# Weights of the filler slots in pairs two to four of a delta-rule mixer

## The diff under test

A second table of weights is made from the first: the slot after the Gram products ("gram") weighs 4.4 instead of 3.2, and the slot after the turned values ("turn_v"), just ahead of the first level, 1.6 instead of 0.8. The sum of all weights goes from 30.8 to 32.8, so every other slot's share falls by 6%. `Front` and `Band` use the new table, and `Joined`, which serves the first pair, keeps the old one. The units, their order and the steps stay as they are.

```diff
-        W = {"gram": 3.2, "T0": 0.8, "turn_v": 0.8, "AxT": 1.0, "TxP": 1.6, "X": 1.1, "Q": 1.0, "R": 1.0}
+        W_FIRST = {"gram": 3.2, "T0": 0.8, "turn_v": 0.8, "AxT": 1.0, "TxP": 1.6, "X": 1.1, "Q": 1.0, "R": 1.0}
+        W_LATER = {**W_FIRST, "gram": 4.4, "turn_v": 1.6}
...
             class Fill:
+                W = W_LATER
+
                 def start(self):
                     self.n, self.spent, self.share = 0, 0.0, 0.0
                     self.whole = sum(self.us(u) for u in self.units)
-                    self.slots = sum(W[s] for s in ALL_SLOTS)
+                    self.slots = sum(self.W[s] for s in ALL_SLOTS)
...
                 def slot(self, name):
-                    self.share += W[name] / self.slots
+                    self.share += self.W[name] / self.slots
                     while self.n < len(self.units) and self.spent + self.us(self.units[self.n]) / 2 <= self.share * self.whole:
                         self.go(1)
...
             class Joined(Fill):
+                W = W_FIRST
+
```

## The program it belongs to

```python
h = rms_norm(x, norm_mix_w)
z = h @ w_in                       # q/k/v of A and B, gates
o_a = chunk_band_attention(qa, ka, va, ...)
# mixer B, per head and chunk
a_mat = jnp.where(tri_strict, jnp.einsum('bhnid,bhnjd->bhnij', k_beta, k) * decay, 0.0)
t_mat = lax.linalg.triangular_solve(eye + a_mat, eye, left_side=True, lower=True)
attn_intra = jnp.where(tri_incl, jnp.einsum('bhnid,bhnjd->bhnij', q, k) * decay, 0.0)
...
x = x + (gates[..., 0, :] * (o_a @ w_proj_a) + gates[..., 1, :] * (o_b @ w_proj_b)) @ w_out
x = x + peer_ffn(rms_norm(x, norm_ffn_w), ...)   # top 16 of 256 per head, gather, weigh
```

## Where the time went without the edit

| | |
|---|---|
| median of 3 runs | 618.29 us (616.84 to 618.54) |
| the profiled execution | 618.5 us; its span 616.3 us on the slowest core, 612.1 on the quickest |
| TensorE busy | 458.7 us (74%) |
| VectorE busy | 346.4 us (56%) |
| ScalarE busy | 154.9 us (25%) |
| GpSimd busy | 244.8 us (40%) |
| granted clock, slices 3 to 24 of 40 | `9889899999999999999999` (near the full clock) |
| DMA share, last 15 slices | 9 tenths in nearly all |

### Its profile

One profiled execution on the slowest core, in us unless ns is written; L12 is line 12 of the kernel. 1 busy time (PEld: TensorE's weight loads), 2 busy tenths in 40 slices (PEclk: granted clock), 3 DMA queues, 4 the chain that ended last, 5 costly groups with the idle time before them and its releaser, 6 DMA issues. The chain is left out here.

```text
span 616.3 us, 9058 instructions; the slowest of 8 cores (612.1 to 616.3 us)
## 1 busy us (share of the span) xinstructions
PE 458.7 (74%) x3432; PEld 288.6 (47%) x3432; DVE 346.4 (56%) x869; ACT 154.9 (25%) x294; POOL 244.8 (40%) x219
## 2 busy tenths in 40 slices
PE   4699999999999899999999888733233336336446
PEld 1356787577777677777676546521000111101011
DVE  3758866367868876753443212588077484345530
ACT  3436422155234414455312111311010010000000
POOL 0533281042416331322131100378756858855740
PEclk9798899999999999999999999975766868776659
DMA  8714492627023701286040499799999999999992
GB/s 246 240 45 127 145 295 100 227 100 255 2 69 92 218 2 69 76 266 206 2 137 0 144 308 300 245 293 334 320 328 326 336 317 333 312 325 333 322 329 108
DMA packets 30586, 126.85 MB, mean 206 GB/s; under 512 B 4392, under 2 KB 5160, under 8 KB 26832
## 3 DMA queue, kind: packets, MB, share of 16 engines
q0 software_dynamic: 18432, 67.12, 33.4%
q1 hardware_dynamic: 12112, 59.16, 30.6%
HBM read 125.98 MB, written 0.28 MB: 205 GB/s over the span
## 5 line engine op out<-in xcount | busy, mean ns | idle before, releaser
L97 POOL TENSOR_TENSOR w_lo<-late,w_hi 128x1024 fp32r<-128x1024 f32 x24 | 56.9, 2376 | 145.7 <-ACT w_hi L91 137.1
L1885 DVE SCALAR_TENSOR_TENSOR pf_product<-query_w,pf_h_rows 128x1024 f32<-128x1024 f32 x57 | 69.2, 1230 | 67.0 <-DMA query_w<-in_down,pf_index 66.8
L1631 POOL DMA_INDIRECT query_w<-in_down,pf_index x57 | 61.9, 1086 | 84.3 <-DVE pf_rest L1853 48.2
L1710 PE MATMUL ps<-out_w,pf_spread 128*64 128x512 f32 x160 | 53.2, 814 | 49.0 <-DVE pf_spread L1896 43.3
L1710 PE MATMUL ps<-pf_up_rest,pf_spread 128*64 128x512 f32 x96 | 36.5, 890 | 58.5 <-DVE pf_spread L1896 43.7
L53 PE MATMUL ps<-h_lo,w_hi 128*128 128x512 f32 x160 | 73.1, 457 | 7.9 <-issue 4.3
L55 PE MATMUL ps<-h_hi,w_hi 128*128 128x512 f32 x160 | 64.5, 403 | 0.0
L54 PE MATMUL ps<-h_hi,w_lo 128*128 128x512 f32 x160 | 64.2, 401 | 0.0
L1710 PEld LDWEIGHTS ps<-out_w,pf_spread 128*64 128x64 f32 x160 | 14.1, 183 | 87.2 <-DVE pf_spread L1896 49.0
L1635 POOL DMA_INDIRECT out_w<-in_up,pf_index x40 | 45.3, 1132 | 10.8 <-issue 10.0
L1710 PEld LDWEIGHTS ps<-pf_up_rest,pf_spread 128*64 128x64 f32 x96 | 8.2, 194 | 86.2 <-DVE pf_spread L1896 47.6
(11 more groups left out here) (311 smaller groups left out, 838.9 us busy)
## 6 DMA issues: line engine op xcount, KB each, us to landing
late<-in_w_small SPq DMA_DIRECT2D x18, 1024.0 KB, 6.7
late<-in_w_kv SPq DMA_DIRECT2D x24, 512.0 KB, 11.7
late<-in_w_proj SPq DMA_DIRECT2D x3, 2048.0 KB, 10.2
out_w<-in_w_out SPq DMA_DIRECT2D x2, 2048.0 KB, 13.0
query_w<-in_w_query SPq DMA_DIRECT2D x2, 2048.0 KB, 25.7
late<-in_w_query SPq DMA_DIRECT2D x2, 2048.0 KB, 17.2
mb_x<-in_xT SPq DMA_DIRECT2D x4, 512.0 KB, 7.8
late<-rows_dram SPq DMA_DIRECT2D x6, 256.0 KB, 12.0
```

The lines of the kernel that those rows point to most:

```text
L97: pool.tensor_tensor(self.part(self.lo, m), self.part(self.raw, m), self.part(self.hi, m).bitcast(F32), ALU.subtract).then_inc(self.lo_mad ...
L1631: pool.indirect_dma_start(down_slot(n), None, down_dram, rows(n)).then_inc(down_in[n % DOWN_RING], 16)
L1710: ins = pe.matmul(ps[halves[half], bank, part], x, weights[:, columns[half]][:, part], start=first, stop=last)
L1885: dve.scalar_tensor_tensor(out=product[:, n % 2, :], in0=down_slot(n), scalar=1.0, in1=h_rows[:], op0=ALU.mult, op1=ALU.mult, accum_out=do ...
```

## Expected

TensorE, over 90% busy, bounds the four pairs, so only its idle gaps can be won. 2.8 us won, less 0.5 us in each of pairs two and three and 0.3 in the fourth, nets 1.5 us: 616.8 us, range 614.4 to 619.2.

## Measured

Slower: a run takes 0.62% more time than it did.

| | before | after |
|---|---|---|
| median, timed together | 619.58 us | 625.33 us |
| ratio | | 1.0062, 95% interval 1.0040 to 1.0084 |
| profiled execution, spans of its cores | 612.1 to 616.3 us | 608.6 to 623.2 us |
| TensorE busy in the span of the slowest core | 458.7 us | 455.7 us |

What follows compares the result with a forecast made beforehand.

Steps and rivals of the forecast that it cites:

- The gain at the start of pairs two and three: Before the first level of pairs two and three: filler brought forward into TensorE's waits, 2.8 us won.
- What is given back in those pairs: Later steps of pairs two and three: the filler moved forward is missing there, costing 0.5 us in each pair.
- The step that failed: Fourth pair: nothing gained at its start, 0.3 us given back at later steps where filler is missing.
- The way to the other side: Levels of three pairs: filler taken away returns whole as VectorE waits, 1.8 us each, time 620.9 us; chance of slower 0.11.

## Looking back

### Why the prediction was wrong

The prediction was 616.8 us, 1.5 us less than before, by three steps: the new weights put filler into waits at the start of the second and third pair and win 2.8 us; some of it comes back as waits at later steps, 0.5 us in each of these pairs; and in the fourth pair nothing is won and only 0.3 us is lost. It came out slower, ratio 1.0062 (1.0040 to 1.0084), which is 3.8 us of some 620.

**The main cause.** In the fourth pair the new weights make TensorE wait for GpSimd, and that pair takes 111.0 us instead of 104.8 us. Its filler projects keys and then values of the band attention. The weights of the values are split into a high and a low part; GpSimd makes the low part in four pieces, each by a subtraction, once ScalarE has made the high part. By the slot rule the units that project the values come forward against the steps of the chain. Worked out from the weights, the slots in which they stand are (v0.0 to v0.7 are the eight units of the values' first chunk, v1.0 is the first of the next):

```
slot               before                          after
third level, TxP   keys, scores                    keys, v0.0, v0.1
fourth level, AxT  keys, v0.0, v0.1                v0.2, v0.3, sums
fourth level, TxP  v0.2, v0.3, sums, v0.4, v0.5    v0.4, v0.5, v0.6, turned p, v0.7
fifth level, AxT   v0.6, turned p, v0.7            v1.0, v1.1, scores
```

Units v0.4 and v0.6 need the third and fourth piece of the low weights. GpSimd makes the third only behind its scaling of the first head pair's probabilities, and that waits for a reciprocal that VectorE computes at the fourth level. It makes the fourth behind a second such scaling. The high part of the third piece was ready at 295.3 us (its cast began at 294.26 us and took 1.03 us), yet GpSimd sat idle until the scaling could run at 307.14 us, 11.8 us later, and split the piece at 308.69 us. Before the change the same order had kept the same split back by 8.3 us, without harm: the third piece was done 1.2 us ahead of its unit, and TensorE waited 0.45 us for the fourth; after it TensorE waited 1.06 us for the third and 2.60 us for the fourth, 3.7 us in all. With GpSimd's two splits put ahead of the scalings, and nothing else changed, these waits were zero and the fourth pair took 105.5 us instead of 111.0 us, against 104.8 us before the change.

The Trainium skill, "TensorE: Matmul & The Clock Gate", section "Architectural detail: the array is 16× 32×32, not 1× 128×128", says "GPSIMD is per-Q7 strict FIFO", that is, each of GpSimd's processors takes its work strictly in the order of its queue. The trace agrees: for 11.8 us a split that could have run stood behind a scaling that could not.

**The clock on top.** In the wait of 2.60 us (four cores) or up to 1.1 us behind it (two cores) the granted clock fell to 0.50, that is from 2.4 to 1.2 GHz. On these six of eight cores this added 1.4 to 2.7 us to the 109.5 us that the fourth pair takes without it. With TensorE kept busy by useless matmuls in the same two waits no core fell and all took 109.5 to 109.6 us. The same waits without such matmuls, in the kernel that had the new weights in the fourth pair alone, brought the clock down on two of eight cores. So idling there is what allows the fall, and does not always bring it, as far as one execution of each kernel shows. The same page of the Trainium skill, in its section "HAM oscillation — how this bites in real kernels", describes a kernel whose waits for DMA throttle the clock, so that the matmuls behind each wait run at the low clock. The trace agrees in kind, with 4 us behind the wait at a clock of 0.50; the waits of that kernel are longer, and here one of 1.06 and one of 2.60 us were enough on six of eight cores.

**The gain at the start of pairs two and three**, 2.8 us by filler put into waits, was right in kind and nearly in size. The wait of 1.14 us ahead of the second pair's first level went away. In the third pair 1.26 and 1.33 us became 0.59 and 0.81 us, so 1.2 us was won there and not 1.7 us. All gaps of TensorE up to the first level, in both pairs and in the median core, went from 4.0 to 1.4 us: 2.6 us won.

**What is given back in those pairs**, taken at 1.0 us, came out at 1.1 us: the gaps from the first level on went from 4.1 to 5.1 us in the median core. The second product of the fifth level, for one, waits 0.85 us for VectorE instead of 0.35 us in both pairs, and ScalarE's copies are waited for longer. The two pairs together became 2.4 us shorter, and 3.0 us shorter when the fourth pair was left alone, ratio 0.9964 (0.9942 to 0.9985); the prediction had 1.8 us for them. The part beyond 1.8 us is luck: with the same 1,246 matmuls the time in which TensorE has no gap went from 115.9 to 114.9 us in these pairs, a term that the prediction did not have, and why is open.

**The step that failed** is the 0.3 us that the prediction took for what the fourth pair loses; it lost 6.2 us. The step was set by looking at VectorE alone: at the start of that pair TensorE does not wait, and later VectorE waits for TensorE, so moving filler seemed free. The fourth pair's filler is another list, though, with inputs that are made while it runs, by ScalarE and GpSimd. More of it moves, too: the prediction took the key and the query unit of the other pairs, 1.8 us, while by the slot rule the three first slots of the fourth pair go from eight, two and three units to ten, three and five. These are five units, 3.6 us by the kernel's own estimates. With no wait there for them to fill, the chain came later: on the slowest core its first level began 20.1 us behind the start of the pair instead of 16.0 us, and its fourth 47.6 instead of 42.6 us. The row that would have told is one of before: TensorE already waited 0.45 us for the fourth piece of the low weights, at 313.96 us. That wait said that the filler had no slack against GpSimd, and against the chain, with which GpSimd goes, the change moved the unit that needs the third piece forward by 2.7 us (due 4.7 us behind the first product of the fourth level, where it came 7.4 us behind it). The fourth pair lost 6.2 us in the median core: 3.2 us in waits for the low weights, about 1.5 us more in its other waits, of which ScalarE's copies are the largest, and 1.5 us by the clock.

**The way to the other side** that the prediction named, filler taken from the levels coming back as waits for VectorE in each of three pairs, had a time of 620.9 us. The kernel did get slower, by some 3.8 us, but not by this mechanism: two of the three pairs got shorter, and the waits that grew in the fourth are for GpSimd and ScalarE.

**The sum.** The lengths of the stages and the timed ratios agree well for the three first kernels and loosely for the other two:

| kernel | three pairs, us against before | timed, of some 620 us |
|---|---|---|
| the change | +3.8 | +3.8 (+2.5 to +5.2) |
| new weights in pairs two and three alone | -3.0 | -2.2 (-3.6 to -0.9) |
| new weights in the fourth pair alone | +4.0 | +4.2 (+2.6 to +5.7) |
| the change, GpSimd's splits ahead | -2.4 | -0.7 (-2.4 to +0.9) |
| the change, TensorE kept busy | +1.1 | +2.7 (+1.2 to +4.2) |

Each is the median over cores of one execution, while the time is that of the slowest core over many, and the last two kernels lie at the edge of their intervals, 1.6 to 1.7 us from the measured middle; that is not explained further. What stays open is what the 1.5 us of other waits in the fourth pair cost. With the splits ahead they are all there, and yet the pair is only 0.7 us longer than before: the old wait of 0.45 us is gone, and TensorE's time without gaps is 0.4 us less, which is not explained either.

### What to carry to other kernels

Filler work that is placed by share of time is not neutral: a weight put on an early slot moves every unit that follows forward against the chain. Before such a move, look for each later unit at how long before it its inputs are ready; a wait of a few tenths of a microsecond there is a sign that the slack is used up. Where a producer in a queue stands behind work that goes with the chain, put it ahead of that work, and where two phases have different fillers, give them different weights: the same weights won 3.0 us in two pairs and lost 4.7 to 6.2 us in the other.

### What the runs showed of the hardware

A wait of 1.06 us and one of 2.60 us, with 1.7 us of work between them, were enough to bring TensorE's clock from 2.4 to 1.2 GHz on six of eight cores in one execution and on two of eight in another, with the same program in that stage; useless matmuls in the waits kept it up on eight of eight in a third. The waits themselves repeated within 0.1 us on all cores, and so did the pair's length wherever the clock did not fall: 104.8 us on eight of eight cores before, and 109.5 to 109.6 us on the cores of the three kernels with these waits or with matmuls in their place.
